# Four neighbouring rows of w_down to a partition, and gate and up columns read with a stride of four, in a fused two-layer MLA / conformer / mixture-of-experts kernel

**Trace summary.** How to read it: one execution, slowest core, us unless ns; L and a number is a source line. 1 busy time by engine, 2 the same in 40 slices (tenths; PEclk the granted TensorE clock), 3 DMA queues, 4 the chain that set the end, 5 groups by cost and what they waited for, 6 DMA issues and landing times.

```text
span 983.8 us, 24987 instructions
## 1 busy us (share of the span) xinstructions
PE 807.7 (82%) x11101; PEld 604.9 (61%) x11101; DVE 275.4 (28%) x783; ACT 215.1 (22%) x406; POOL 1.5 (0%) x10
## 2 busy tenths in 40 slices
PE   3799998889697797667997999979668699777675
PEld 2575674566375675455785888758456587556453
DVE  1103304311631221101223665451552122211112
ACT  2214112311431111011125133340531122111010
POOL 0000000000000000000000000000000000000000
PEclk9799997779798999879999999989879899979778
DMA  9987874107939999999999544622209964999996
GB/s 357 379 302 269 286 283 151 64 1 287 396 136 418 417 366 419 425 418 420 424 339 330 178 164 171 250 92 86 86 10 410 420 277 179 415 422 416 425 418 250
DMA packets 70669, 284.21 MB, mean 289 GB/s; under 512 B 3521, under 2 KB 11841, under 8 KB 62017
## 3 DMA queue, kind: packets, MB, share of 16 engines
q1 hardware_dynamic: 70592, 283.05, 73.3%
HBM read 281.99 MB, written 1.05 MB: 288 GB/s over the span
## 4 chain that ended last, share of the span: by engine, by line
PE 62%; DMA 27%; DVE 6%; ACT 2%; issue 2%; SPq 1%; DVEq 0%; ACTq 0%
DMA ring<-w_up 15%; PE ps L794 12%; DMA ring<-w_down 10%; PE ps L594 6%; PE ps L810 6%; PE ps L666 6%; PE ps L647 5%; PE ps L402 4%; PE ps L775 3%; PE ps L508 3%; PE ps L445 3%; DMA ring<-ada_w 2%; PE ps L803 2%; PE ps L420 1%; PE ps L562 1%
## 5 line engine op out<-in xcount | busy, mean ns | idle before, releaser
L794 PE MATMUL ps<-ring,work 128*32 128x128 f32 x6016 | 209.5, 300 | 81.6 <-DMA ring<-w_gate 44.6
L794 PEld LDWEIGHTS ps<-ring,work 128*32 128x32 f32 x6016 | 189.3, 121 | 104.4 <-issue 57.6
L995 ACT ACTIVATE work<-ps 128x128 f32<-128x128 f32 x47 | 13.1, 278 | 399.3 <-PE ps L794 399.3
L810 PE MATMUL ps<-ring,work 128*32 128x256 f32 x1504 | 92.9, 385 | 8.9 <-DMA ring<-w_down 8.5
L1395 DVE TENSOR_TENSOR work<-ps,work 128x128 f32<-128x128 f32 x47 | 13.7, 292 | 268.3 <-PE ps L794 268.3
L810 PEld LDWEIGHTS ps<-ring,work 128*32 128x32 f32 x1504 | 51.7, 111 | 36.3 <-DMA ring<-w_down 11.0
L775 PE MATMUL ps<-work 32*128 32x256 f32 x816 | 63.5, 420 | 5.9 <-issue 3.2
L666 PE MATMUL ps<-hT,ring 128*128 128x256 f32 x256 | 58.0, 389 | 3.9 <-ACT hT L854 3.9
L995 ACT ACT_TABLE_LOAD x47 | 60.3, 1283 | 1.2 <-issue 0.3
L666 PEld LDWEIGHTS ps<-hT,ring 128*128 128x128 f32 x256 | 49.3, 194 | 14.0 <-issue 6.8
L1208 DVE SCALAR_TENSOR_TENSOR work<-work,vecs 128x256 f32<-128x256 f32 x136 | 54.2, 480 | 0.0
(11 more groups left out here) (247 smaller groups left out, 728.5 us busy)
## 6 DMA issues: line engine op xcount, KB each, us to landing
ring<-w_gate SPq DMA_DIRECT2D x32, 2048.0 KB, 16.6
ring<-w_up SPq DMA_DIRECT2D x32, 2048.0 KB, 20.6
ring<-w_down SPq DMA_DIRECT2D x32, 2048.0 KB, 22.7
ring<-ada_w SPq DMA_DIRECT2D x24, 2048.0 KB, 11.4
ring<-pw SPq DMA_DIRECT2D x8, 1024.0 KB, 11.5
ring<-w_uq SPq DMA_DIRECT2D x3, 1536.0 KB, 10.0
ring<-w_dqkv SPq DMA_DIRECT2D x2, 2048.0 KB, 20.7
ring<-w_o SPq DMA_DIRECT2D x2, 2048.0 KB, 9.7
```

The costliest lines, as they stand in the source:

```text
L794: ins = mm(PS[BLK * q:BLK * q + BLK, i, 0:P], hgb[:, k, :], w[:, k, q * P:(q + 1) * P], start=(k == 0), stop=(k == KD - 1))
L810: ins = mm(PS[BLK * q:BLK * q + BLK, 3, 0:T], aT[:, k * BLK:(k + 1) * BLK], down[:, k, q * T:(q + 1) * T], start=(k == 0), stop=(k == KF - 1))
L995: A(sg, PS[:, 0, 0:P], ACT.Silu).then_inc(silu_done[l], 1)
```

**Starting point.**

| what | value |
|---|---|
| median of 3 runs | 990.77 us (985.22 to 990.93) |
| the profiled execution's own time | 985.63 us |
| its span | 983.8 us |
| mean granted TensorE clock | 0.910 |
| TensorE matmul busy | 807.7 us (82%) |
| VectorE busy | 275.4 us (28%) |
| ScalarE busy | 215.1 us (22%) |
| moved by DMA | 284.21 MB, mean 289 GB/s |
| chain by engine | PE 62%, DMA 27%, DVE 6% |

**Computes.**

```python
def moe_ffn(h, gates, w_gate, w_up, w_down):      # h (1, 256, 1024); w_gate, w_up (16, 1024, 512)
    out = jnp.zeros_like(h)                       # w_down (16, 512, 1024)
    for e in range(N_EXPERTS):
        a = jax.nn.silu(h @ w_gate[e]) * (h @ w_up[e])
        out = out + gates[..., e:e + 1].astype(h.dtype) * (a @ w_down[e])
    return out
...
    x = x + gate2 * moe_ffn(h, gates, w_gate[i], w_up[i], w_down[i])
```

**Change tried.** w_down is read with four consecutive rows to a partition: partition p holds rows 4p to 4p + 3, one run of 16 KB in memory, where before it held rows p, p + 128, p + 256 and p + 384, four runs of 4 KB. So that the transposed product fits, column group q of gate and up now computes the hidden columns 4m + q instead of 128q + m: TensorE reads the moving operand, 128 columns of fp32, in steps of four elements. Sizes and counts of instructions stay.

```diff
             if kind == "down":
-                return w_down[u[2], i].rearrange("(k p) n -> p k n", p=P)
+                return w_down[u[2], i].rearrange("(p k) n -> p k n", p=P)
...
                         for k in range(KD):
                             for q in range(4):
-                                ins = mm(PS[BLK * q:BLK * q + BLK, i, 0:P], hgb[:, k, :], w[:, k, q * P:(q + 1) * P],
+                                ins = mm(PS[BLK * q:BLK * q + BLK, i, 0:P], hgb[:, k, :],
+                                         w[:, k, :].rearrange("p (m q) -> p q m", q=4)[:, q, :],
                                          start=(k == 0), stop=(k == KD - 1))
```

**Effect.** Slower: a run takes 7.3% more time than it did.

The kernel after takes 1063.26 us (median) against 990.59 us of the kernel before, a ratio of 1.0731 with a 95% interval of 1.0673 to 1.0788: 7.3% slower. Its profiled execution took 1058.39 us, with a span of 1056.6 us. Three of its four executions took 1058.39 to 1063.26 us; the fourth, with a mean granted clock of 0.731 where these three had 0.941 to 0.949, took 1167.7 us and is left out of the ratio.

The account below looks back on a forecast made before the run. In the expert stages, weight transfers bound experts with one block and TensorE those with many. Counting 6 us saved by longer runs and a hidden stride, it predicted 985 us, range 973 to 1040.

Parts of the forecast that it names:

- Longer runs save time in the stretches bound by transfers: Expert stages: w_down in 128 runs of 16 KB, not 512 of 4 KB, saves 8 us, of which 6 are counted.
- the 0.3 us that had been counted for each expert's 15: Expert weight loads: 384 fewer runs at some 13 ns a run on one of 16 engines save 0.3 us per expert.
- The fp32 matmuls, at 218 ns per four overlapping ones of 128 columns, are slow enough to hide the stride: Gate and up: reading moving columns 16 bytes apart was expected to leave the 3.49 us a block unchanged; called the weak step.
- The rival: Gate and up take 7 us a block, adding 56 us, about 1045 us; slower by over 1% had chance 0.33.
- The 16 counted: Blocks bound by TensorE, from 461 to 521 us and 787 to 842 us: 115 / 7.25 = 16, at 3.5 us each.

**Why the prediction was wrong.**

**The main cause.** The kernel became 7.3% slower because TensorE reads the moving operand of gate and up at less than half the rate when its fp32 elements lie 16 bytes apart. A block of 32 tokens spends 7.38 us in gate and up instead of 3.49. With the stride alone, and w_down still in 4 KB runs, the kernel took 1065.92 us; with the longer runs alone it took 983.65 us against 989.26 us.

**Step by step.**

- *Longer runs save time in the stretches bound by transfers; counted: 6 us.* This held. Runs of 16 KB in place of 4 KB lifted the rate of saturated stretches by about 2%, from 416-420 to 425-428 GB/s, which is close to the 0.3 us that had been counted for each expert's 15, and the kernel with this half alone gained 5.6 us, ratio 0.9947 (0.9925 to 0.9969).
- *The fp32 matmuls, at 218 ns per four overlapping ones of 128 columns, are slow enough to hide the stride.* This is the step that failed. The four then took 461 ns. Slowness per column was no slack: 1.7 ns a column became 3.6 ns. The prediction called it the weak step, since no strided moving operand stood in its rows, and yet took it as the likeliest case; its range ended at 1040 us, below the 1045 of its own rival.
- *The rival: the stride halves the reading rate, 16 blocks bound by TensorE pay 3.5 us each, and the time is 1045 us.* The mechanism was right and the sum too small. The price at full clock was 3.9 us a block. The number of blocks that paid was too low: before the change the chain held 27 whole blocks of gate and up and 6 halves (the up half, behind a wait for w_up to land), 117 us in all. The 16 counted are those of the two long stretches; 11 whole ones lie elsewhere, five of them in a row from 336 to 371 us. After the change the chain holds 33 whole blocks and 7 halves, 272 us. The six whole blocks more belong to experts with a single block: two stand at the start of layer 0, and two in each layer stand at the end of the row that opens with the experts of several blocks (a row of 5 whole blocks became 7 in layer 0, one of 8 became 10 in layer 1). Behind the slower blocks their weights had landed in time, and each took 11.1 us where a new expert's 6.3 MB need about 15 at 426 GB/s. Which expert a block belongs to is worked out from the times at which the refills of w_down are issued. The sum also left out that waiting would shrink, an error to the other side, so that 1045 us came that near is partly luck.

**Why 73 us and not 183.** If all 47 blocks paid 3.89 us and nothing absorbed it, the loss would be 183 us. TensorE's busy time in gate and up grew by 149 only, because the blocks that had run at the lower of the two clocks had little to lose (the figures stand in the last part). On the chain gate and up grew by 155 us in the two expert stages, while waits for weights to land shrank by 86 us: transfers went on behind the slower matmuls, and TensorE then waited less for them. Whether the longer runs still save anything beside the stride is open: both halves together took 1063.26 us, and the stride alone 1065.92 us in a single run, a difference that one run does not settle.

**What the stride costs, and when.** With a stride of two elements gate and up took 3.65 to 3.71 us a block and the kernel 990.78 against 989.26 us (ratio 1.0019, 0.9995 to 1.0043). With two neighbours and then a jump of 32 bytes they took 3.70 to 3.71 us. So one element per 16-byte piece doubles the time of the matmul, and two elements per piece cost 5 to 6%. The Trainium skill, page Advanced Engine Details and Errata, section SBUF Cachelines, says that at least two hits on a line of 16 bytes are needed to absorb the latency of the SRAM; the three patterns agree with it to within 5 to 6%, and one element per piece costs a factor of 2.1 here. That the border lies every 16 bytes was not tried by a pair across it. That the four column groups overlap has no part in it: with the groups on different rows at any time the block stayed at 7.38 us, and in a projection whose matmuls run one after the other the same stride took each from 438 to 908 ns, 3.55 ns a column against 3.60 in the overlapping groups.

**What to carry to other kernels.**

Let a matmul's moving operand take at least two elements in a row from each 16-byte piece of SBUF; a layout change that needs a stride of 16 bytes on an fp32 operand doubled the matmul's time here, at full clock. If a transfer is to get longer runs, put the permutation where it is free: here, storing w_down with its rows reordered gave the longer runs with no stride and gained 0.5%. And count what a slower engine costs over all blocks that the chain holds, the short runs and the halves between two landings too, and not only over the two longest stretches; then take off what it no longer has to wait.

**What the runs showed of the hardware that was not expected.**

- The price of a strided stream is per column and the same for one stream as for four that overlap: 908 ns / 256 columns = 3.55 ns for one, 461 / 128 = 3.60 ns for four together, which read four times as many elements in the same time.
- The slower kernel ran at a higher granted clock. Stretches of the expert stages, before, with granted clock, DMA share and GB/s last:

```profile
280.38:521.30 240.92, 195.43 (x4632) 152.48 (x4632) 45.39 (x145) 36.18 (x47) 0.00 (x0) 0.92 0.97 393
...
732.70:976.80 244.10, 193.35 (x4439) 149.89 (x4439) 43.46 (x138) 34.62 (x45) 0.00 (x0) 0.90 0.88 363
```

and after:

```profile
282.22:567.36 285.14, 269.27 (x4632) 183.74 (x4632) 45.39 (x145) 36.17 (x47) 0.00 (x0) 0.98 0.82 336
...
776.30:1049.60 273.30, 258.11 (x4439) 177.31 (x4439) 43.48 (x138) 34.61 (x45) 0.00 (x0) 0.98 0.77 324
```

Before, TensorE stood waiting for landings for longer, and the granted clock was 0.92 and 0.90; after, 0.98 in both stages.

- The strided matmuls gained almost nothing from the higher clock. Here are stretches of 2.5 us that hold gate and up alone, with granted clock, DMA share and GB/s last; a clock of 0.50 is the lower level, 1.2 GHz, and 1.00 the higher, 2.4 GHz. Before:

```profile
core 0: us, PE busy (x) PEld busy (x), PEclk, DMA share, GB/s
280.50:283.00 2.50, 2.50 (x52) 2.32 (x56) 0.50 0.00 0
462.00:464.50 2.50, 2.50 (x102) 2.50 (x95) 1.00 1.03 433
```

and after:

```profile
283.00:285.50 2.50, 2.50 (x52) 1.83 (x48) 0.50 0.00 0
286.50:289.00 2.50, 2.50 (x52) 1.61 (x44) 1.00 0.03 7
```

Without the stride a stretch holds 52 records of matmuls at the lower clock and 102 at the higher. With the stride it holds 52 at either. Other stretches of this length in which TensorE is busy with gate and up throughout hold, at the lower clock, 50 to 56 records without the stride and 45 to 52 with it, and 52 with it at the higher. So the strided matmuls run at nearly the same rate at both levels, which is about the rate of unstrided ones at the lower: there the stride costs little. The first block of layer 0 shows it too: a good part of it ran at the lower clock in both kernels, and it grew from 5.35 to 7.53 us, by 2.2 and not by 3.9. So the busy time in gate and up grew by 358.4 - 209.5 = 149 us and not by 47 x 3.89 = 183: part of these matmuls had run at the lower clock before, at an average of 209.5 / 47 = 4.5 us a block against 3.49 at the full one.
